# One hybrid encoder layer on eight cores: folds that stay in PSUM, another order of three output products, and another end of the expert stage

### What is the reference?

```python
def fft_long_conv(u, kf, d):
    uf = jnp.fft.rfft(u, n=2 * L, axis=1)
    y = jnp.fft.irfft(uf * kf[None], n=2 * L, axis=1)[:, :L]
    return y + u * d
...
z = v
for o in range(HY_ORDER):              # two orders
    z = gates[o] * fft_long_conv(z, kf[:, o], hy_bias[o])
...
# expert_block: U and V are 16384 x 2048 tables in HBM, e_ the picks
a = jnp.einsum('tkd,td->tk', U[e_], h_)
w = g_ * jax.nn.gelu(a, approximate=False)
out = jnp.einsum('tk,tkd->td', w, V[e_])
...
h = layer_norm(alpha * h + ffn, ln2_g, ln2_b)
```

### Which lines change?

In `LongConvs` the tiles `F` and `real_part` are gone. `fold` writes even plus odd and even minus odd back into the piece's own two PSUM banks. The products read them there; the product of the two imaginary parts is written over its own input in PSUM; the two products with the real part become one instruction of 1024 columns. A pair of banks is free when the last of these reads is done (`re_ready`), no longer at the fold. PE's order has product 2 whole behind `back` of half 1.

In `Experts`, rows 124 and 126 aren't added by DVE but by PE, with a 128 x 64 matrix that carries their weights. The last row is gathered by four indirect DMAs of 512 columns each, with four indices that DVE makes after the dot products, and each quarter is added when it has landed. The result lies on 128 partitions x 1024 columns (columns 1024 to 2047 on the upper partitions); two statistics on 128 partitions are joined over the partition pairs by two small matmuls. The root's table is loaded ahead by an activation of one column. Gain, bias and scale are four DVE instructions of 512 columns that read PSUM first; POOL and ACT have no part in them.

```diff
@@ LongConvs
-        self.F = work.sb("input_sums", [P, 2, 2, 2, UNIT])
-        self.re_part = work.sb("real_part", [P, 2, 2, UNIT])
...
             if kind == "piece":
-                pe.wait_ge(self.folded, i + 1)
+                pe.wait_ge(self.re_ready, i + 1)
...
+    def fold(self, dve, m):
+        even, out = self.even[:, m % 2], self.banks("piece", m)
+        plus, minus = out[:, 0:2, :], out[:, 2:4, :]
+        dve.wait_ge(self.even_kept, m + 1)
+        dve.tensor_tensor(plus, even, minus, ALU.add)
+        dve.tensor_tensor(minus, even, minus, ALU.subtract).then_inc(self.folded, 1)
...
-        for out, u, g in ((re_part, 1, 1), (prod[:, 0, :, :], 0, 0), (im_part, 1, 0), (prod[:, 1, :, :], 0, 1)):
-            last = dve.tensor_tensor(out, F[:, u, :, :], G[:, g, :, :], ALU.mult)
-        last.then_inc(self.multiplied, 1)
+        dve.tensor_tensor(im_part, F[:, 1, :, :], G[:, 0, :, :], ALU.mult)
+        dve.tensor_tensor(F[:, 1, :, :], F[:, 1, :, :], G[:, 1, :, :], ALU.mult).then_inc(self.im_by_im, 1)
+        dve.tensor_tensor(prod, F[:, 0, :, :].unsqueeze(1).to_broadcast([P, 2, 2, UNIT]), G, ALU.mult
+                          ).then_inc(self.multiplied, 1)
+        dve.wait_ge(self.im_by_im, m + 1)
         dve.wait_ge(self.multiplied, m + 1)
-        dve.tensor_tensor(prod[:, 0, :, :], prod[:, 0, :, :], re_part, ALU.subtract).then_inc(self.re_ready, 1)
+        dve.tensor_tensor(prod[:, 0, :, :], prod[:, 0, :, :], F[:, 1, :, :], ALU.subtract).then_inc(self.re_ready, 1)
@@ Experts
-    ONE_SUM = LAST - 3
+    ONE_SUM = LAST - 5
+    ON_TENSOR = (LAST - 4, LAST - 2)
...
+        pool.wait_ge(self.last_split, 1)
+        quarters = table.rearrange("e (q c) -> (e q) c", q=4)
+        for q in range(4):
+            pool.indirect_dma_start(self.place(n)[:, q * 512:(q + 1) * 512], None, quarters,
+                                    bass.IndirectOffsetOnAxis(self.last_picks[:, q:q + 1], 0)
+                                    ).then_inc(self.quarter_landed[q], 16)
...
+    def result(self, q):
+        half = q // 2
+        return self.acc[half * OWN:(half + 1) * OWN, Mixing.OUT_BANK + q % 2, :]
...
-        keep_clock(pe, self.acc[:, 0, :], self.consts["ones"], 16)
+        keep_clock(pe, self.acc[:, 0, :], self.consts["ones"], 4)
         pe.wait_ge(self.used, self.ONE_SUM)
+        for q in range(4):
+            pe.matmul(self.result(q), fold, self.out[:, 0, q * 512:(q + 1) * 512], start=True, stop=False)
+        pe.wait_ge(self.pairs_ready, len(self.ON_TENSOR))
+        for x, n in enumerate(self.ON_TENSOR):
+            self.wait_rows(pe, n)
+            for q in range(4):
+                mm = pe.matmul(self.result(q), self.pair_weights[:, x, :], self.place(n)[:, q * 512:(q + 1) * 512],
+                               start=False, stop=False)
+        for q in range(4):
+            pe.wait_ge(self.quarters, q + 1)
+            mm = pe.matmul(self.result(q), fold, self.out[:, 1, q * 512:(q + 1) * 512], start=False, stop=True)
+            mm.then_inc(self.folded, 1)
...
+    def vector_norm(self, dve, link):
+        for x in range(2):
+            dve.wait_ge(self.folded, 3 + x)
+            last = dve.bn_stats(self.stats[:, x, :], banks[x])
+        link(last)
+        dve.bn_aggr(self.mv[:, :], self.stats[:, :, :]).then_inc(self.half_ready, 1)
+        dve.wait_ge(self.both_ready, 1)
+        link(dve.tensor_copy(self.both[:, :], self.acc[:, 0, 0:3]))
+        dve.scalar_tensor_tensor(var, apart, apart, var, ALU.mult, ALU.add).then_inc(self.var_ready, 1)
+        for x in range(2):
+            dve.scalar_tensor_tensor(self.X[:, chunks[x]], banks[x], mean, self.gain[:, chunks[x]], ALU.subtract,
+                                     ALU.mult).then_inc(self.gained, 1)
+            if x == 0:
+                dve.wait_ge(self.std_ready, 1)
+                link(dve.reciprocal(self.rstd[:, :], self.std[:, 0:1]))
+        for x in range(2):
+            dve.scalar_tensor_tensor(part, part, self.rstd[:, :], self.bias[:, chunks[x]], ALU.mult, ALU.add
+                                     ).then_inc(self.ready, 1)
@@ block.tensor
-            mixing.product(pe, 2, (0, 1, 2))
             mixing.back(pe, 1)
-            mixing.product(pe, 2, (3,))
+            mixing.product(pe, 2)
```

More of the change, by code:

```diff
@@ L1806, in accumulate @@
             self.wait_rows(dve, n)
             if n >= self.ONE_SUM + 1:
[L1809 removed]
+                dve.wait_ge(self.used, done)
             elif n >= PICKS + 2:
[L1811 to L1816 removed]
+                dve.wait_ge(self.used, done - 1)
@@ L2067, in _ @@
                 experts.gather(pool, a, n)
-            pool.wait_ge(experts.params_landed, 32)
-            for q in range(2):
-                experts.add_bias(pool, q)
 def build(nc, a):
```

180 lines of the change are left out of this document (110 added, 70 removed).

### What does the profiler show before the change?

How to read it: one execution, slowest core, us unless ns; L and a number is a source line. 1 busy time by engine, 2 the same in 40 slices (tenths; PEclk the granted TensorE clock), 3 DMA queues, 4 the chain that set the end, 5 groups by cost and what they waited for, 6 DMA issues and landing times.

```text
span 1057.1 us, 9135 instructions; the slowest of 8 cores (1040.6 to 1057.1 us)
## 1 busy us (share of the span) xinstructions
PE 604.1 (57%) x2570; PEld 441.5 (42%) x2570; DVE 738.0 (70%) x914; ACT 251.2 (24%) x398; POOL 552.0 (52%) x287
## 2 busy tenths in 40 slices
PE   2999888999999988998797789100000000000004
PEld 0676678888787766777652543000000000000002
DVE  5788835565455458399965855978888777777777
ACT  1567614344334345210010410210101000000001
POOL 2355445433233235176632608585858777787831
PEclk9999989999999999998899899655555555555557
DMA  8547356644445355464247959999999999999992
GB/s 207 130 137 208 124 155 203 202 153 134 132 142 166 124 166 161 160 238 159 82 156 216 343 203 312 317 334 337 334 346 332 336 348 333 331 351 341 336 354 100
DMA packets 50085, 244.27 MB, mean 231 GB/s; under 512 B 6441, under 2 KB 11881, under 8 KB 29108
## 3 DMA queue, kind: packets, MB, share of 16 engines
q0 software_dynamic: 18432, 134.23, 37.2%
q1 hardware_dynamic: 31604, 109.47, 32.7%
HBM read 233.19 MB, written 10.49 MB: 231 GB/s over the span
## 4 chain that ended last, share of the span: by engine, by line
DMA 21%; DVE 13%; issue 9%; POOL 7%; PE 7%; ACT 1%; DVEq 0%; SPq 0%; POOLq 0%; ACTq 0%
DMA norm_bias<-peer_v,picks 7%; DMA expert_rows_idft<-peer_u,picks 2%; DMA expert_rows_x<-peer_u,picks 2%; POOL expert_rows_w_out L1778 2%; DMA expert_rows_idft<-peer_v,picks 2%; DMA h_own<-peer_v,picks 2%; PE mixing_acc L1242 2%; DMA norm_gain<-peer_u,picks 2%; DMA expert_rows_w_out<-peer_u,picks 2%; DVE products L1279 2%; PE mixing_acc L1253 2%; DVE expert_sums L1815 2%; DVE real_part L1279 1%; POOL expert_rows_x L1778 1%; DMA norm_bias<-ln_b 1%
## 5 line engine op out<-in xcount | busy, mean ns | idle before, releaser
L244 PE MATMUL mixing_acc<-ones_sb 128*128 128x128 f32 x72 | 11.9, 339 | 363.1 <-DVE expert_sums L1815 363.1
L146 POOL TENSOR_TENSOR in_w_split<-raw_weights,in_w_split 128x1024 fp32r<-128x1024 f32 x44 | 112.5, 2561 | 170.3 <-ACT in_w_split L140 170.3
L244 PEld LDWEIGHTS mixing_acc<-ones_sb 128*128 128x128 f32 x72 | 11.5, 251 | 363.9 <-issue 363.8
L892 PE MATMUL in_acc<-h0T_split,in_w_split 128*128 128x512 f32 (+1 forms) x320 | 120.9, 378 | 8.9 <-DVE in_w_split L146 5.3
L894 PE MATMUL in_acc<-h0T_split,in_w_split 128*128 128x512 f32 (+1 forms) x320 | 120.3, 376 | 0.0
L893 PE MATMUL in_acc<-h0T_split,in_w_split 128*128 128x512 f32 (+1 forms) x320 | 120.3, 376 | 0.0
L146 DVE TENSOR_TENSOR in_w_split<-raw_weights,in_w_split 128x1024 fp32r<-128x1024 f32 x44 | 85.5, 1947 | 46.9 <-ACT in_w_split L140 46.7
L140 ACT ACTIVATE in_w_split<-raw_weights 128x1024 fp32r<-128x1024 f32 x88 | 89.2, 1052 | 26.0 <-DMA raw_weights<-w_in 23.9
L892 PEld LDWEIGHTS in_acc<-h0T_split,in_w_split 128*128 128x128 f32 x320 | 60.9, 190 | 21.7 <-issue 11.2
L525 PE MATMUL filter_spectrum_acc<-taps_sum_difference,filter_dft 128*128 128x256 f32 x256 | 64.8, 403 | 2.8 <-DVE spectrum_piece L625 2.7
L893 PEld LDWEIGHTS in_acc<-h0T_split,in_w_split 128*128 128x128 f32 x320 | 61.0, 191 | 10.0
(11 more groups left out here) (304 smaller groups left out, 1535.3 us busy)
## 6 DMA issues: line engine op xcount, KB each, us to landing
raw_weights<-w_in SPq DMA_DIRECT2D x88, 512.0 KB, 4.9
spectra<-spectrum_piece SPq DMA_DIRECT2D x16, 512.0 KB, 3.3
filter_spectrum<-spectra SPq DMA_DIRECT2D x16, 512.0 KB, 3.4
h<-x SPq DMA_DIRECT2D x4, 1024.0 KB, 13.6
w_out_rows<-w_out SPq DMA_DIRECT2D x4, 1024.0 KB, 5.6
wq_in_Y<-peer_wq SPq DMA_DIRECT2D x4, 1024.0 KB, 15.1
wq_in_w_out<-peer_wq SPq DMA_DIRECT2D x4, 1024.0 KB, 8.9
w_pairs<-f_w SPq DMA_DIRECT2D x8, 256.0 KB, 7.9
```

Of the source, the lines that this page charges most:

```text
L146: engine.tensor_tensor(self.part(i, 1), self.raw[:, i % RAW, :], self.part(i, 0).bitcast(F32), ALU.subtract).then_inc(self.lo_ready[i % 2], 1)
L892: pe.matmul(out, hi, xs[:, 0, k, 0:cols], start=k == 0, stop=False)
```

### How fast was the old version?

| what | us |
|---|---|
| median of 3 runs | 1062.81 |
| the three runs | 1059.28, 1062.81, 1081.14 |
| profiled execution | 1058.81 |
| its span, slowest core (6) | 1057.1 |
| spans of the 8 cores | 1040.6 to 1057.1 |

### What was predicted before the run?

Expert stage bound by gathers; in the convolutions before it PE and DVE wait for each other. Folds 19.9 plus end 9.8, order 0, make 29.7 us: 1058.8 to 1029.1, plus 1.4 gives 1030.5 us; range 1020 to 1044.

### Did it help?

Run time went down by 2.5%.

| | before | changed |
|---|---|---|
| median, us | 1062.6 (4 runs) | 1035.5 (4 runs: 1031.7 to 1036.5) |
| profiled execution, us | 1058.81 | 1031.71 |
| its span, slowest core | 1057.1 (core 6) | 1030.2 (core 4) |

The ratio is 0.975, 95% interval 0.973 to 0.977: faster, 27 us by the medians. The forecast was 1030.5 us. In some executions of any of these kernels the cores of one die show a lower granted clock and take some per cent longer; the ratios leave these out, the medians don't. A ratio tells a difference only if it is more than 2% from 1.

A forecast was written before the change was run, and what follows sets the result against it.

The forecast's parts named there:

- first term: Convolutions: folds in PSUM end DVE's waits for POOL and PE's idle times, saving 16.7 + 3.2 = 19.9 us.
- its second: Behind the last landing: less DVE and PE work, no table load, quarter gathers; 9.8 us saved.
- its third: Product 2 of the convolutions moved whole behind `back` of half 1: buys 0 to 0.5 us, costed at 0.
- to the own back transform: Convolutions: PE's steps up to the own rows of half 0 begin 16.7 us earlier, without idle time and low clock.
- DVE's tail: From half 0's gate to the last spectrum sum, 23.5 us on DVE: 3.2 us saved, between 2.2 and 4.2.
- rivals 1 and 2: Convolutions: PSUM writes cost 0.2 us more each, 1038.5 (beyond 1038: 0.11), or 1.79 us each, 1082 (0.03).
- the cover: Behind half 1's `back`: load waits hide the later `last_products`, so the move costs 0; uncovered, 2.6 us.
- without effect on the sums of L1474: Sign before the gathers: `last_products` waits longer behind `back`, but DVE's residual sums are not delayed.
- The idle time before `back`: Sign of error in the convolutions: PE idling before `back` of the own rows by more than 2 us.
- Rival 3: Convolutions gain but the loads behind them don't come earlier, so only the end counts: 1050 us; chance 0.08.
- L to end 21.4: Base of the end's saving: last landing near 1035.7 us, span end 1057.1, so 21.4 us between them.
- PE's last matmul more than 3 us behind L: Sign of error at the end: PE's last matmul ending over 3 us after the last landing; forecast was 1.95.

The follow-up runs named there:

- e4b: Changed kernel with folds written to SBUF again, products read from there, banks free at the fold; repeat run: median 1064.5 us, ratio 0.996 to the kernel before.
- e1: Kernel before with only the convolutions' part (folds in PSUM, joined product, later bank release), order and end as before: median 1063.7 us against 1071.8, ratio 0.991.
- e1b: The same folds-only version of the kernel before, run again in another series: median 1046.7 us against 1069.2, ratio 0.976.
- e6: Changed kernel with rows 124 and 126 added by DVE, none by PE: median 1045.9 us, ratio 0.974 to the kernel before.
- e5: Changed kernel with the last row gathered by one DMA, still added in quarters: median 1041.3 us, ratio 0.977 to the kernel before.
- series 1: First follow-up runs, on one chip: folds alone, end alone, old order, folds in SBUF; kernel before there 1071.8 us.
- series 2 and 3: Later follow-up runs on two other chips, variants of the changed kernel and repeats; kernel before there 1066.6 and 1069.2 us.

### Why the prediction held, and where it didn't

The forecast of 1030.5 lies 5 us below the median and within its range. Its first term was right, its second was mis-sized by 3.6 us, its third (the order, at 0) left out a cost, and that the whole comes out as near as it does is partly luck, as the sum below shows.

**The folds: 19.9 us forecast, 21.4 measured.** By the prediction's own steps, core 4 after against core 6 before: to the own back transform 16.9 (forecast 16.7); DVE's tail from the gate of half 0 to the last sum 20.5 us where 23.5 were the earlier trace rows, 3.0 (forecast 3.2); and 2.0 us that it left out: the own back transform of half 0 takes 5.37 us for 7.35, without the idle time before it. These add up to 21.9 on this pair of cores. A piece is 4.59 us (4.6). PSUM writes cost 0.69 to 0.70, so rivals 1 and 2 fall. The rule of the Trainium skill on PSUM sources (VectorE: DVE Perf Modes, The TRN2 errata) isn't borne out by this form: reading, writing or updating PSUM in place, 512 columns take 0.69 us, and with all operands in SBUF and POOL idle 0.68 to 0.69 before. e4b shows that the wait for POOL is the cause, not the joined product: 126.0 us with the folds in SBUF, 104.9 in PSUM. What the prediction didn't say is that this gain needs the clock: it took PE's 7.14 us a step as given, and at 0.82 to 0.85 the same edit gave 10 us.

**The order: 0 forecast, 1.4 us lost on the mean of all profiles,** 0.6 between the two first ones. The step that failed is the cover. The prediction held that the first sum of the residual would wait for loads and not for PE, and took the place of DVE's split (L1603) behind POOL's as given ("without effect on the sums of L1474"). But `last_products` came 3.7 us later with the new order, not 2.6, that sum 2.5 us later (23.4 for 20.9 us behind the last spectrum sum), and whether DVE or POOL splits first is then open: on 2 cores of the first profile, and 16 of 72 in all, POOL is first and the gathers start some 5.7 us later. The idle time before `back` (2.94 us, above the 2 us that the prediction named) was the sign. The mechanism is the prediction's own, DVE waiting for POOL in SBUF, in a place where it wasn't looked for. Rival 3 falls by e1 and e1b.

**The end: 9.8 us forecast, 6.2 measured.** This term was mis-sized, in two ways. First the base: "L to end 21.4" took L from the window where the share falls to 0.55. The last packet is at 1037.5, so it was 19.6 on core 6 and 18.8 on the mean. With it falls the picture that DVE was 5.0 us late: the earlier trace rows's 5.20 us is row 126 and the four quarters of the last row, and DVE began those as they landed; from L to its end there were 3.2 us on all cores. Second, what remains behind L: 12.8 us on core 4 against 11.1. The last addition ends at L + 1.3 (forecast 0.85); the last matmul at L + 3.0 (1.95), since PE was at granted clock 0.50 and still at row 126; both statistics stand behind it, 1.5 us from the matmul to the aggregate where one statistic was counted (0.85); from there to the end 8.3 us, as forecast. PE's last matmul more than 3 us behind L was named as a sign of error: it ends at L + 2.6 to 3.6 on the eight cores, so three of them show it and core 4 just does not. That 64 column matmuls run together was right: eight records of 512 columns 1.94 us, where sixteen took 7.08 in a row before.

**What each part of the end is worth,** by the runs: the two rows on PE 2.5 us (e6 against e4b), quarters of the last row 0.8 behind L (e5), paid back or not by a later L of up to 1 us; the rest, 6.2 - 2.5 - 0.8 = 2.9 us, is left for the norm on 128 partitions without the table load (1.28 us before). That last part was not taken alone, and the split takes for granted that the parts add up.

The sum: 21.4 + 6.2, less 0.6 and 1.8 us by which the path and the gathers were longer in the changed profile (in series 1, quarters and whole row differ by -0.5 us there, so no effect of the change), is 25.2 on the mean of the cores. The whole spans fell by 23.3 on the mean, since in the changed profile the convolutions also began 1.9 us later. The slowest core and the medians show 27, and which core is the slowest depends on when its convolutions begin: against the forecast's 29.7 us that difference is luck, not mechanism. The +1.4 us from the profiled execution to the median was 3.8.

### What carries over to other kernels?

Before you move work of one engine behind a critical step because later work waits anyway, look at what that delays on the other engines: here it opened a race between DVE and POOL that costs 5.7 us on some cores. Before you book a gain that makes PE the bound, look at the granted clock at which you booked it: a stage bound by DVE hides a clock of 0.82, one bound by PE doesn't. If DVE and POOL work side by side on SBUF tiles, look for DVE instructions that last 2.5 times their like; an operand left in PSUM frees them. Take the last landing from the last DMA packet, not from where the mean share falls, and when work is moved to PE near the end, count its queue and the clock after its idle time.

### What did the runs show of the hardware that was not expected?

The convolutions with folds in PSUM ran at granted clock 1.00 on all eight cores in the first profile and on the two chips of series 2 and 3, and at 0.81 to 0.86 on the chip of series 1; whether that is the chip or its state at the time, one series can't tell. The last rows' DMAs end with a tail: on core 6 before, the rate fell to 131 GB/s at 1035.5 us and the last packet ended 2 us later. Gathers of 128 MB took 403 to 405 us in the first profiles and series 1, and 408 to 409 in series 2 and 3. DVE and POOL both split weights in SBUF, and who begins first decides: DVE's first split takes 2.2 to 2.3 us on 96 of 112 cores and 4.3 to 6.4 on the 16 where POOL is first. The four quarter gathers began over 6.7 us on POOL (994.11 to 1000.79 on core 4), yet the first one's addition began only 1.4 us ahead of the last packet.
